# Folding w_k into the queries and reordering the gate recurrences and the chunk loop of an mLSTM stage

## The diff under test

The queries are projected with the product w_q w_k' (formed once, during the input stage, by four small matmuls and one VectorE copy over w_q), and the scores and the state use x_cv itself as key. So the second projection of each 512-token block ("kf") goes, and the per-chunk key matmul takes the identity as its weights. The gates' exponential and logarithm come first on ScalarE, ahead of the first query evacuations, and TensorE's work between the steps of the recurrence is spread anew, with z of chunk 0 among it. In the loop TensorE's transposes ("back") move from before the o projection to the end of the iteration, the query projection moves ahead of the scores, and VectorE's back step moves from the iteration's end to its head, of one chunk earlier. The skip product of GpSimd now also waits for the scores, which read x_cv.

```diff
 # order of the rotating PSUM banks
-            order += [("mg", 0)]
+            order += [("mg", 0), ("qk", 0)]
-    order += [(n, h) for h in range(4) for n in ("q", "kf")]
-    order += [(n, 4) for n in ("q", "kf")]
-    order += [(n, c) for c in range(2) for n in ("k", "v", "z", "o")]
+    order += [("q", h) for h in range(4)]
+    order += [("q", 4), ("z", 0), ("k", 0), ("v", 0), ("o", 0), ("k", 1), ("v", 1), ("z", 1), ("o", 1)]
     for c in range(NT):
         if c < NT - 5:
-            order += [(n, c + 5) for n in ("q", "kf")]
+            order += [("q", c + 5)]
...
 # GpSimd, skip_x(c)
+                pool.wait_ge(l_s, c + 1)
...
 # TensorE, front_block(b, h): the "kf" matmul goes; front_kv(c), for "k":
-                        m = pe.matmul(o[:, h * 128:(h + 1) * 128], lhsT=src, rhs=wqkv[:, j, h, :], start=True, stop=True,
-                                      skip_group_check=True)
+                        m = pe.matmul(o[:, h * 128:(h + 1) * 128], lhsT=src, rhs=ident_bf[:] if j == 1 else wqkv[:, j, h, :],
+                                      start=True, stop=True, skip_group_check=True)
 # TensorE, scores(c)
-                    m = pe.matmul(ps[3][:, h * 128:(h + 1) * 128], lhsT=kTb[(c // 4) % 2][:, h, tin(c)],
+                    m = pe.matmul(ps[3][:, h * 128:(h + 1) * 128], lhsT=xcv[:, h, tok(c)],
...
 # TensorE, gate_products()
+                o = take(("qk", 0))
+                for h in range(4):
+                    m = pe.matmul(o[:, h * 128:(h + 1) * 128], lhsT=wT[:, h, :], rhs=wT[:, 4 + h, :], start=h == 0, stop=True,
+                                  skip_group_check=True)
+                m.then_inc(m_rot, 1)
...
 # TensorE, gate recurrences
-            for h in range(4):
-                front_block(0, h)
-            pe.wait_ge(n_wo, 128)
+            front_block(0, 0)
+            front_block(0, 1)
             pe.wait_ge(g_v, 4)
...
+            front_block(0, 2)
+            front_block(0, 3)
             pe.wait_ge(g_v, 8)
...
+            front_block(1, 0)
+            pe.wait_ge(n_wo, 128)
+            front_gate(0)
             pe.wait_ge(g_v, 13)
...
-            front_block(1, 0)
-            for c in range(2):
-                front_kv(c)
-                front_gate(c)
-                front_out(c)
+            front_kv(0)
+            front_out(0)
+            front_kv(1)
+            front_gate(1)
+            front_out(1)
 # TensorE, chunk loop
                 update(c)
+                if c < NT - 5:
+                    front_block((c + 5) // 4, (c + 5) % 4)
                 if c + 1 < NT:
                     scores(c + 1)
-                if c < NT - 5:
-                    front_block((c + 5) // 4, (c + 5) % 4)
                 if c < NT - 2:
                     front_kv(c + 2)
                     front_gate(c + 2)
+                if c < NT - 2:
+                    front_out(c + 2)
                 if c >= 1:
                     back(c - 1)
-                if c < NT - 2:
-                    front_out(c + 2)
 # ScalarE: the evacuation of "kf" goes
             act.wait_ge(m_xcv, 4 * NB)
-            for h in range(4):
-                front_block(0, h)
             act.wait_ge(g_v, 3)
             act.activation(out=LF, in_=GFr, func=AF.Exp, bias=col(0), scale=-1.0).then_inc(g_a, 1)
             act.wait_ge(g_a, 1)
             act.activation(out=LF, in_=LF, func=AF.Ln, bias=1.0).then_inc(g_a, 1)
+            for h in range(4):
+                front_block(0, h)
+            front_block(1, 0)
...
 # VectorE
+                kind = ("qk", 0)
+                dve.wait_ge(m_rot, use[kind] + 1)
+                dve.tensor_copy(out=wqkv[:, 0, :, :].rearrange("p h d -> p (h d)"), in_=bank(kind)[:]).then_inc(freed(kind), 1)
...
             for c in range(NT):
+                if c >= 2:
+                    back(c - 2)
                 outputs(c)
...
                 moments(c)
-                if c >= 1:
-                    back(c - 1)
             finish_stats(NT - 1)
+            back(NT - 2)
             back(NT - 1)
```

More of the change, by code:

```diff
@@ L373, in front_block @@
                           skip_group_check=True).then_inc(m_rot, 1)
-                o = take(("kf", 4 * b + h))
-                pe.matmul(o[:], lhsT=wqkv[:, 1, h, :], rhs=xcv[:, h, cols], start=True, stop=True,
-                          skip_group_check=True).then_inc(m_rot, 1)
             def front_gate(c):
@@ L401, in scores @@
                         ready(("q", c + h))
-                        ready(("kf", c + h))
                 if c >= 1:
@@ L510, in gates @@
                         ready(("mg", 0))
+                        ready(("qk", 0))
                     else:
@@ L633, in front_block @@
                 evac(("q", 4 * b + h), qTb[p][:, h, :])
-                evac(("kf", 4 * b + h), kTb[p][:, h, :])
             def front_keys(c):
@@ L639, in front_keys, with front_gate @@
                 evac(("k", c), ktb[c % 2][:].rearrange("p h d -> p (h d)"))
-            def front_gates(c):
+            def front_gate(c):
                 if c >= 8 and c % 4 == 0:
@@ L644, in front_gates, with front_out @@
                 evac(("z", c), zsb[(c // 4) % 2][:, c % 4, :], AF.Silu)
+            def front_out(c):
                 if c >= 3:
@@ L673, in norm @@
                                    scale=smb[c % 2][:, 56 + h:57 + h], bias=smb[c % 2][:, 60 + h:61 + h]).then_inc(l_ln, 1)
[L675 to L678, removed]
+            front_gate(0)
+            front_keys(0)
+            front_out(0)
+            front_keys(1)
+            front_gate(1)
+            front_out(1)
             for c in range(NT):
@@ L688, in _ @@
                 if c < NT - 2:
-                    front_gates(c + 2)
+                    front_gate(c + 2)
+                    front_out(c + 2)
             norm(NT - 1)
```

## The computation

```python
xch = silu(conv(x_m)).reshape(B, S, 4, 128)          # x_cv, by heads
q = einsum('bshd,hde->bshe', xch, wq_m)
k = einsum('bshd,hde->bshe', xch, wk_m)
v = einsum('bshd,hde->bshe', xmh, wv_m)
gates = concat([q, k, v]) @ w_if + b_if              # i_pre, f_pre for each head
# mlstm_chunkwise(q, k * 128**-0.5, v, i_pre, f_pre), for each chunk, carry (C, n, m):
s_qk = (q @ k.T) * exp(d - m_t)                      # d from cumsum(log sigmoid(f_pre)) and i_pre, causal
num = s_qk @ v + inter * (C @ q)
den = sum(s_qk) + inter * (n @ q)
h = num / max(|den|, exp(-m_t))
C, n = decay * C + v (wa * k), decay * n + sum(wa * k)
# after the chunks
h = sigmoid(o_m) * h
y_m = (head_layernorm(h) * mnorm_g + skip_m * x_cv) * silu(z_m)
```

## Baseline

| what | value |
|---|---|
| median of 3 runs | 1593.35 us (1591.51 to 1598.41) |
| the profiled execution's own time | 1591.81 us |
| its span, slowest core | 1590.3 us (cores 1577.0 to 1590.3) |
| busy over the span: PE, DVE, ACT, POOL | 87%, 54%, 60%, 16% |
| 164.4 to 187.5 us (recurrences and first projections): PE busy, granted clock | 13.45 of 23.10 us, 0.63 |
| 193.5 to 378 us (chunk loop): PE, DVE, ACT, POOL busy | 157.46, 159.62, 117.12, 89.55 of 184.50 us |
| the same stretch, granted TensorE clock | 0.99 |

### Its profile

The page is one execution under the profiler, slowest core; times in us unless marked ns, Lnnn a source line. Parts: engine busy times, 40 slices in busy tenths (PEclk is TensorE's granted clock), DMA queues, the critical chain, the costliest instruction groups (busy, mean ns, idle before and its releaser), DMA issues. The chain is left out here.

```text
span 1590.3 us, 34597 instructions; the slowest of 8 cores (1577.0 to 1590.3 us)
## 1 busy us (share of the span) xinstructions
PE 1379.7 (87%) x11364; PEld 775.4 (49%) x11364; DVE 856.1 (54%) x2283; ACT 948.8 (60%) x1555; POOL 252.9 (16%) x335
## 2 busy tenths in 40 slices
PE   3777588887599999899998999989996999859998
PEld 2444355444355565555665555655563444424443
DVE  2988388889645422543226433263323777715554
ACT  4776466656326777666775767757694666612222
POOL 6652044455400001000010000010001000000000
PEclk9888799999799999999999999989998999969999
DMA  9860000033000003000030000030003110045553
GB/s 194 225 164 23 1 2 1 2 27 29 1 1 1 2 2 28 2 2 1 2 28 2 2 1 2 2 28 2 2 1 60 15 14 1 1 122 209 199 205 146
DMA packets 47995, 69.65 MB, mean 44 GB/s; under 512 B 30288, under 2 KB 31440, under 8 KB 47824
## 3 DMA queue, kind: packets, MB, share of 16 engines
q1 hardware_dynamic: 14544, 52.34, 10.0%
q0 software_dynamic: 33280, 15.10, 8.5%
HBM read 65.75 MB, written 16.78 MB: 52 GB/s over the span
## 5 line engine op out<-in xcount | busy, mean ns | idle before, releaser
L1092 ACT ACTIVATE pt<-psw 128x1024 bf16<-128x1024 f32 (+1 forms) x576 | 509.8, 963 | 181.8 <-PE psw L1030 178.3
L1047 PE MATMUL psw<-V,pt 128*128 128x129 bf16 x4224 | 345.3, 223 | 11.7 <-DVE osb L1145 6.0
L1047 PEld LDWEIGHTS psw<-V,pt 128*128 128x128 bf16 x4224 | 243.4, 98 | 136.6 <-issue 131.6
L1030 PE MATMUL psw<-qd,shared 64*128 64x512 bf16 (+3 forms) x1152 | 215.5, 368 | 7.2 <-ACT pt L1092 3.7
L1008 PE MATMUL psw<-hT,shared 128*128 128x512 bf16 x768 | 184.8, 385 | 10.6 <-POOL V L981 6.5
L984 POOL TENSOR_TENSOR dsm<-dsm,dmhalf 128x4 f32<-128x4 f32 x32 | 32.3, 1009 | 732.8 <-DVE dsm L1172 732.8
L364 PE MATMUL psw<-hT,wm_bf 128*128 128x512 bf16 x512 | 131.6, 403 | 11.0 <-DMA wm_bf<-w_in 3.7
L1263 PE MATMUL psw<-hT,shared 128*128 128x512 bf16 x512 | 123.1, 385 | 2.1 <-PEq L925 1.3
L1008 PEld LDWEIGHTS psw<-hT,shared 128*128 128x128 bf16 x768 | 71.6, 99 | 85.5 <-issue 18.4
L1030 PEld LDWEIGHTS psw<-qd,shared 64*128 64x128 bf16 x1152 | 59.6, 92 | 99.4 <-issue 53.4
L1458 ACT ACTIVATE junk<-hT 128x1024 bf16<-128x1024 f32 x32 | 33.8, 1057 | 114.6 <-DVE hT L1473 114.6
(11 more groups left out here) (201 smaller groups left out, 2027.3 us busy)
## 6 DMA issues: line engine op xcount, KB each, us to landing
hT<-x SPq DMA_DIRECT2D x32, 512.0 KB, 4.2
out<-hT SPq DMA_DIRECT2D x32, 512.0 KB, 3.0
shared<-w_in POOLq DMA_DIRECT2D x24, 256.0 KB, 7.1
kT<-x SPq DMA_DIRECT2D x9, 512.0 KB, 6.2
zs<-x SPq DMA_DIRECT2D x8, 512.0 KB, 6.4
scr<-x SPq DMA_DIRECT2D x8, 512.0 KB, 6.1
vc<-x SPq DMA_DIRECT2D x7, 512.0 KB, 7.6
shared<-w_out POOLq DMA_DIRECT2D x12, 256.0 KB, 11.9
```

The costliest lines, as they stand in the source:

```text
L1030: x = pe.matmul(pair(s)[:, m, f:512], lhsT=keys(h, kb * 128, 128)[r, :], rhs=qdb[(8 * h + g) % NQ][r, f:512], start=True, stop=True, skip_ ...
L1047: x = pe.matmul(ps[4 + a // 3][:, (a % 3) * 129:(a % 3 + 1) * 129], lhsT=ptb[s % NP][:, m, t * 128:(t + 1) * 128], rhs=V1b[h % 2][:, kb, : ...
L1092: act.activation(out=ptb[s % NP][:, :, f:512], in_=pair(s)[:, :, f:512], func=AF.Exp).then_inc(d_exp, 1)
```

## A guess before measuring

The prediction took the chunk loop as a ring through TensorE and VectorE, bound by neither alone. Loop 27 us plus recurrences 5 less added product 1 gave 31 us gained: 1562 us, range 1547 to 1578 us.

## Timing with the edit

The kernel now needs 0.6% less time.

The changed kernel takes 0.994 of the time before (95% interval 0.9917 to 0.9962): medians of 1585.6 against 1593.42 us over 15 runs each, about 9.5 us by the ratio. In six of the twelve fast runs of the changed kernel, but in only two of 17 of the kernel before, two cores had a lowered granted clock (mean about 0.94, the others 0.96) and ended last: such runs of the changed kernel took 1584.9 to 1590.3 us, its other six 1576.5 to 1582.9 us, and the kernel before without such cores 1590.5 to 1593.7 us.

The account below looks back on a forecast made before the run.

Parts of the forecast that it names:

- the 27 us expected from the chunk loop: Chunk loop: a chunk falls from 7.28 us to 6.1 to 6.7, likeliest 6.4, so 31 x 0.88 = 27 us.
- the ring through TensorE: Chunk loop: transposes wait 27.9 us for mask and norm, delaying o projection and attend; VectorE then idles almost a microsecond.
- own 6.1 us, plus what it loses to GpSimd: Chunk loop after the change: VectorE's work of 6.1 us and its loss to GpSimd remain, 6.1 to 6.7 us, likeliest 6.4.
- the removed pause: Chunk loop: VectorE's back step (1.09 us) fills the time, almost a microsecond, in which it waited for the attend.
- The rival: Chunk loop: small SBUF operations behind GpSimd's products every chunk, 0.9 us more each; about 1594 us; same 0.04, slower 0.03.
- Its other half: Head of the chunk iteration: scores must wait for the back step to empty the shared bank; no separate size given.
- The transposes' wait: Chunk loop, TensorE: 27.9 us waiting for mask and norm, which are ready beforehand once the transposes come last.
- The fold of w_k: Chunk loop: removing kf relieves TensorE and ScalarE but is mostly off the path; no size given.
- The recurrences: Exp and Ln first save about 4 of the scan's 6.17 us wait, z of chunk 0 another 1 to 2; 5 summed.
- The product of w_q and w_k: The added product costs under 1 us, counted as 1 us in the sum.

## Review

### Why the prediction was wrong

It forecast 1562 us (1547 to 1578), a gain of 31 us; the median is 1585.6 us, with a ratio of 0.994 (0.9917 to 0.9962).

**The main cause.** Of the 27 us expected from the chunk loop 5.3 came: its 31 periods fell from 225.1 to 219.8 us (means of the cores). The change broke the ring through TensorE, and the loop then ran against a second ring, through GpSimd, which was almost as long and which the change left as it was. In this ring the last step of VectorE's moments starts GpSimd; GpSimd does a power, the skip product and the gating product, one right behind the other; VectorE's second product on the state stands still until the gating product is over; and then come the mask, the values and the next moments. In a quiet chunk it takes 6.88 us, before the change and after it; the ring through TensorE took 7.04 us in the kernel before, where one chunk of about 7.7 us in every four or five made up the difference. In the kernel before it reads:

```profile
290.21 0.38 DVE L854 BATCH_NORM_AGGREGATE sm<-sm 128x2 f32<-128x6 f32 x4
...
292.17 1.04 POOL L309 TENSOR_TENSOR shared<-shared,part 128x512 bf16<-128x512 bf16 x1
...
293.16 0.20 DVE L825 SCALAR_TENSOR_TENSOR sm<-sm 128x4 f32<-128x4 f32 x1
...
293.30 1.16 POOL L331 TENSOR_TENSOR xmy<-hs,zs 128x512 bf16<-128x512 f32 x1
...
294.06 0.95 DVE L819 TENSOR_TENSOR Cn<-Cn,Ebc 128x516 f32<-128x516 f32 x1
...
297.09 0.38 DVE L854 BATCH_NORM_AGGREGATE sm<-sm 128x2 f32<-128x6 f32 x4
```

From moments (L854) to moments are 6.88 us, and the state's product (L819) ends 0.55 us after the gating product (L331), though the state's update waits for no semaphore of GpSimd. In the changed kernel the same steps run from 272.28 to 279.17 us, and the state's product ends 0.54 us after the gating product. With the skip and the gating product at full size but moved behind the state's update, the 31 chunk periods fell from 219.8 to 191.6 us and the kernel to 0.9738 (0.9718 to 0.9757) of the time before, with the whole computation in it.

**The step that failed** is what the prediction let remain once the ring through TensorE was broken: VectorE's "own 6.1 us, plus what it loses to GpSimd", taken together as 6.4 us. It took the hold-up by GpSimd as a small addition to VectorE's work, and not as a link of a ring with a length of its own: 6.88 us, and 7.9 us in the eight chunks in which GpSimd also issues a load of weights. The loss was put too low as well. A mean of 551 ns for the tiny normaliser operation (128x4, on the layer norm's statistics), 0.2 us where undisturbed, was read as a loss that would stay about the same. It became 914 ns, where 155 to 160 ns are its own. And the 6.1 us already held part of the other loss: the state's second product takes 0.70 us by itself, 0.95 us in the stretch from which the 6.1 us were read, and 1.29 us in the mean of the changed kernel. Together VectorE loses about 0.76 + 0.59 = 1.35 us a chunk to GpSimd in the changed kernel, which then takes 7.09 us a chunk (6.88 us in a quiet one) and not 6.4. VectorE's own need, 6.1 us less about 0.3 us or about 5.8 us, was put too high, and what GpSimd takes from it far too low.

**Why the removed pause gave so little.** GpSimd's skip product starts about 1.97 us behind the start of the last step of VectorE's moments, before the change and after it. Before the change VectorE did the back step and then waited about 0.8 us for the attend, and so it came to the tiny operation at 293.16 us, when the skip product, which lasted to 293.21 us, was almost over. Without the pause VectorE arrives 0.8 us earlier, 0.13 us after the product's start, and stands until it ends. The pause did not lie on the ring through GpSimd: the state's second product ends behind the gating product, whenever VectorE gets there. With the old order put back and the fold kept, a quiet chunk took 6.88 us again and the loop 220.9 us, with 18.0 us of idle time before the outputs; in the new order's 219.8 us that idle time is down to 1.7 us, with 15.8 us more in the two held-up operations.

**The rival** named in the prediction, no gain because small SBUF operations fall behind GpSimd's products in every chunk, came nearest to what happened. Its price of 0.9 us more in each chunk was too high: the tiny operation grew by 0.36 us in the mean, and the state's product, which is not small and which it did not name, by 0.17 us (1.12 to 1.29 us). Its other half, scores waiting for the back step to empty the shared bank, is in the trace with 32.0 us but did not set the time: with both products cut to one column that wait was still 17.9 us and the loop took 190.2 us. There VectorE idles 13.0 us ahead of its back step, so this ring may be the next limit, at about 6.1 us a chunk; no run takes it away.

**The ring before the change** was read rightly, but in a quiet chunk it was only 0.16 us longer than the one behind it. With the products cut to one column in the kernel before, a quiet chunk still took 7.03 us, the loop fell only by 12.0 us to 213.1, and VectorE's idle time before the outputs was 34.7 us; in the new order the same removal is worth 29.6 us. So with GpSimd out of the way the rest of the change, order and fold together, does give 22.9 us (213.1 to 190.2). The transposes' wait fell as forecast, from 27.9 to 10.8 us.

**The fold of w_k** into the queries, called mostly off the path, was worth more than the order: 4.2 us of the loop's 5.3 (225.1 to 220.9 us with the old order, mean of the cores, the skip product's new wait for the scores included). The new order without the fold was not run.

**The recurrences** were sized well. From the turning of the gates (TensorE's first transpose in the recurrences) to the first attend it took 28.4 us before and 23.8 after (means of the cores), 4.6 us against 5 forecast. The scan waits 2.27 us for the exponential and the logarithm instead of 6.17.

**The product of w_q and w_k** was put at under 1 us. Without its forming the input stage took 109.4 us from the gate weights' product to the last gate matmul, with it 112.0, so about 2.5 us by one run. It takes a turn of its own in the rotation of three PSUM banks, among the projections.

These terms sum to about +2.2 - 4.6 - 5.3 = -7.7 us against 9.5 measured (2.2 is 112.0 less the 109.8 of the kernel before). Behind the loop the code is the same, yet the six cores of the profiled run whose clock was not lowered took 1162.8 us from the last attend to the end, against 1167.6 us before (all eight cores); no run here tells why. With these 4.8 us the sum is -12.5 us, close to the 13 us that lie between the runs without a lowered clock (medians 1579.0 and 1592.1 us); the measured 9.5 us also hold the runs in which two cores had one.

### What to carry to other kernels

Before an idle pause of one engine is removed, ask whether it lies on the ring that sets the period, and how long the next ring is. Follow the loop from one operation back to itself through every other engine, with the waits that no semaphore shows: here the next ring was 6.88 us long where the broken one had been 7.04, and of the 16.3 us of idle time that the new order removed (18.0 to 1.7), 15.8 us came back as longer operations. A tiny operation whose mean is several times its shortest one (551 against 152 ns) shows such a hold-up before the change; look for what it waits for, and for the larger operations that wait with it. Then place GpSimd's elementwise work beside VectorE's reads of PSUM: on top of the reordering, which had given 0.994, a move of two calls gave 0.9738. The move alone, in the old order, was not run.

### What the hardware showed

VectorE's operations with two SBUF operands stand still while a GpSimd product runs: a 155 ns operation took 1.08 us, and it and the product ended together. Operations that take one operand from PSUM, or only one from SBUF, kept their length beside the same products: the values product 0.68 us, the moments 0.87 us for four. The Trainium skill, page "SBUF — State Buffer", section "SBUF: two separate sides", says that the port pair which VectorE and GpSimd share is an exclusive lock, held for the whole instruction, and that a VectorE operation with two SBUF inputs needs it only against a GpSimd operation that reads SBUF. The traces agree: 155 or 160 ns when free, 914 ns in the mean when held.

Not expected was how sharp it is: with the skip product cut to one column, the tiny operation took 0.15 us where it started 0.06 us ahead of the gating product and 1.08 us where it started 0.09 us behind it, in neighbouring chunks of one run. But to be first is not always enough: in the eight chunks with a load of weights the state's second product came up 0.31 us ahead of the gating product, while the skip product still ran, and stood until the gating product too was over (2.02 us where 0.70 are its own).
